# Turned halves in two PSUM banks, and five pieces of work in other places, in an eight-core decoder trunk

**Trace summary.** The page is one execution under the profiler, slowest core; times in us unless marked ns, Lnnn a source line. Parts: engine busy times, 40 slices in busy tenths (PEclk is TensorE's granted clock), DMA queues, the critical chain, the costliest instruction groups (busy, mean ns, idle before and its releaser), DMA issues.

```text
span 504.4 us, 6119 instructions; the slowest of 8 cores (498.7 to 504.4 us)
## 1 busy us (share of the span) xinstructions
PE 476.4 (94%) x2317; PEld 391.4 (78%) x2317; DVE 403.0 (80%) x379; ACT 352.3 (70%) x392; POOL 58.2 (12%) x61
## 2 busy tenths in 40 slices
PE   0989999999999989999999999989999999999984
PEld 0767888878889858888888788878888788888773
DVE  3666777774496489999979699998999799868772
ACT  4466777746753569877786799688778598675751
POOL 0034222242400013001011010200000020000000
PEclk9989999999999999999999999999999999999988
DMA  7981863666984589999999999999999999999801
GB/s 213 296 259 42 238 216 132 245 165 190 289 300 166 153 280 287 337 340 332 335 331 338 324 343 336 323 340 338 331 339 334 337 336 340 335 326 327 309 14 44
DMA packets 22734, 136.92 MB, mean 271 GB/s; under 512 B 2704, under 2 KB 3216, under 8 KB 8112
## 3 DMA queue, kind: packets, MB, share of 16 engines
q1 hardware_dynamic: 22432, 135.76, 82.3%
q0 software_dynamic: 272, 0.75, 0.5%
HBM read 135.98 MB, written 0.52 MB: 271 GB/s over the span
## 4 chain that ended last, share of the span: by engine, by line
PE 56%; issue 21%; DVE 12%; ACT 4%; DMA 3%; POOL 2%; SPq 1%; POOLq 0%; ACTq 0%; DVEq 0%
PE ps L438 17%; PE ps L440 16%; PE ps L439 16%; DVE low L418 7%; DMA xt_raw<-xt 3%; ACT high L413 1%; PE ps L701 1%; PE ps L859 1%; SPq L501 1%; PE ps L746 1%; DVE vstat L1457 1%; DVE xs_lo L1239 1%; DVE tb L1263 1%; DVE a_lo L1428 1%; ACT xs_hi L944 1%
## 5 line engine op out<-in xcount | busy, mean ns | idle before, releaser
L418 DVE TENSOR_TENSOR low<-raw,high 128x2048 fp32r<-128x2048 f32 x114 | 260.6, 2320 | 7.4 <-ACT high L413 7.2
L413 ACT ACTIVATE high<-raw 128x2048 fp32r<-128x2048 f32 x114 | 215.9, 1917 | 30.8 <-DMA raw<-w 20.8
L438 PE MATMUL ps<-high,a_hi 128*128 128x512 f32 (+1 forms) x352 | 138.3, 393 | 13.5 <-DVE low L431 11.5
L439 PE MATMUL ps<-low,a_hi 128*128 128x512 f32 (+1 forms) x352 | 135.0, 384 | 0.0
L440 PE MATMUL ps<-high,a_lo 128*128 128x512 f32 (+1 forms) x352 | 135.0, 384 | 0.0
L438 PEld LDWEIGHTS ps<-high,a_hi 128*128 128x128 f32 x352 | 66.9, 190 | 29.1 <-DVE low L431 12.3
L440 PEld LDWEIGHTS ps<-high,a_lo 128*128 128x128 f32 x352 | 66.8, 190 | 13.2
L439 PEld LDWEIGHTS ps<-low,a_hi 128*128 128x128 f32 x352 | 66.9, 190 | 12.0
L438 PE MATMUL ps<-high,ht_hi 128*128 128x512 f32 x136 | 55.4, 407 | 3.2 <-DVE ht_lo L1478 3.2
L439 PE MATMUL ps<-low,ht_hi 128*128 128x512 f32 x136 | 54.5, 400 | 0.0
L440 PE MATMUL ps<-high,ht_lo 128*128 128x512 f32 x136 | 54.4, 400 | 0.0
(11 more groups left out here) (181 smaller groups left out, 604.1 us busy)
## 6 DMA issues: line engine op xcount, KB each, us to landing
raw<-w SPq DMA_DIRECT2D x114, 1024.0 KB, 19.3
raw<-w SPq DMA_DIRECT2D x8, 512.0 KB, 11.5
xt_raw<-xt SPq DMA_DIRECT2D x7, 512.0 KB, 9.2
xr<-x SPq DMA_DIRECT2D x7, 512.0 KB, 5.5
xr<-x SPq DMA_DIRECT2D x7, 256.0 KB, 4.8
xt_raw<-xt SPq DMA_DIRECT2D x2, 256.0 KB, 6.7
h<-x SPq DMA_DIRECT2D x1, 512.0 KB, 17.9
mask_stage<-level_masks SPq DMA_DIRECT2D x1, 512.0 KB, 6.6
```

Source lines behind the costliest of these rows:

```text
L413: nc.scalar.activation(w_hi(u), w_raw(u), ACT.Copy).then_inc(hi_done, 1)
L418: nc.vector.tensor_tensor(w_lo(u), w_raw(u), f32(w_hi(u)), ALU.subtract).then_inc(lo_done, 1)
L438: pe.matmul(out, s_hi, m_hi, start=first, stop=False)
L439: pe.matmul(out, s_hi, m_lo, start=False, stop=False)
```

**Timings so far.**

| | us |
|---|---|
| time, median of 3 runs (lowest to highest) | 502.54 (501.45 to 502.57) |
| the profiled execution's own time | 506.17 |
| span of its slowest core, core 4 | 504.4 |
| spans of cores 0 to 7 | 501.4, 501.2, 498.7, 500.3, 504.4, 500.2, 500.9, 500.7 |
| core 4: TensorE, VectorE, ScalarE busy | 476.4, 403.0, 352.3 |
| core 4: DMA | 136.92 MB, 271 GB/s over the span |

**Task.**

```python
def swiglu(h, w_gate, w_up, w_down):
    return (jax.nn.silu(h @ w_gate) * (h @ w_up)) @ w_down

def gmlp_mixer(h, w_in, b_in, ln_g, ln_b, w_s, b_s, w_out):
    z = jax.nn.gelu(h @ w_in + b_in)
    u, v = z[..., :E], z[..., E:]
    v = layer_norm(v, ln_g, ln_b)
    vc = v.reshape(B, S // C, C, G, E // G)
    ws = w_s * jnp.tril(jnp.ones((C, C), dtype=w_s.dtype))
    sv = jnp.einsum('gts,bnsgc->bntgc', ws, vc) + b_s.T[None, None, :, :, None]
    return (u * sv.reshape(B, S, E)) @ w_out

def reference(x, ...):
    h = x
    for i in range(2):                        # i = 0: GLA, i = 1: gMLP
        y = rms_norm(h, norm_mix[i])
        y = gla_mixer(y, ...) if i == 0 else gmlp_mixer(y, ...)
        h = h + y
        h = h + swiglu(rms_norm(h, norm_ffn[i]), w_ffn_gate[i], w_ffn_up[i], w_ffn_down[i])
    return rms_norm(h, norm_final)
```

**Patch.**

- `turned_at`: the turned tiles go to the banks in pairs, tiles 0, 1 and 4, 5 to bank 6, tiles 2, 3 and 6, 7 to bank 7. `turned` counts pairs, and `turn_hi` and `turn_lo` wait for pairs instead of halves. For the second half ScalarE waits for the low parts of earlier pairs. As bank 7 is now written by the first turn too, the wait for the kept rows stands in front of that turn.
- GLA: the third output unit waits for the low parts of six turned tiles, the fourth for eight, instead of eight for both. Weight unit 15 is cut in two halves on VectorE, around `heads_normed(1)` and ahead of `turn_lo(0, 1)`; ScalarE cuts it before squaring the heads, and cuts unit 16 there too.
- Stage starts: two tiles of the first features product, not one, come before the second turn.
- SwiGLU ends: the second half of the third last unit's product comes behind the first half of the second last.
- End of `f1`: VectorE makes the low part of the last unit after the last hidden panel, not before.
- gMLP: the copy of a spread row at panel `u` 1 comes behind the first `vn_hi`, not behind the weight cuts ahead of it.

```diff
@@ -347,6 +347,10 @@
         def tile(t):
             return slice(t * P, (t + 1) * P)
 
+        def turned_at(kt):
+
+            return ps[:, 6 + kt % 4 // 2, tile(kt // 4 * 2 + kt % 2)]
+
         def half(i):
             return slice(i * BANK, (i + 1) * BANK)
 
@@ -742,9 +746,10 @@
 
             def turn(n, i, source):
 
-                for k in range(4):
-                    mm = pe.transpose(ps[:, 6 + i, tile(k)], source[:, tile(4 * i + k)], ident[:, :])
-                mm.then_inc(turned, 1)
+                for kt in range(4 * i, 4 * i + 4):
+                    mm = pe.transpose(turned_at(kt), source[:, tile(kt)], ident[:, :])
+                    if kt % 2:
+                        mm.then_inc(turned, 1)
 
             def rows_half(u, parts, i, first, last):
 
@@ -771,6 +776,7 @@
                     rows_half(u, parts, 1, False, at == len(rows) - 1)
                     if at == 0 and n < 4:
                         pe.wait_ge(h_added, 2 * n - 1)
+                        wait(pe, row_kept, SPREAD_BEFORE[MAIN[n - 1][0]])
                         turn(n, 0, h)
 
             def mixed(u):
@@ -799,8 +805,8 @@
             pe.wait_ge(y_done, 4)
             turn(0, 1, y)
             rows_half(out_units[1], mixed(out_units[1]), 1, False, False)
-            pe.wait_ge(a_lo_done, KT)
             for u in out_units[2:]:
+                pe.wait_ge(a_lo_done, 2 * (u - out_units[0]) + 2)
                 rows_half(u, mixed(u), 0, False, u == out_units[-1])
             second_halves([(u, mixed(u)) for u in out_units[2:]], 1)
 
@@ -829,12 +835,10 @@
 
 
                 a, b = (st.units[(phase,) + panel_of] for panel_of in order[:2])
-                features_product(phase, a, BANK, 2, range(0, 1))
+                features_product(phase, a, BANK, 2, range(0, 2))
                 pe.wait_ge(h_added, 2 * TURN[phase])
-
-                wait(pe, row_kept, SPREAD_BEFORE[phase])
                 turn(TURN[phase], 1, h)
-                features_product(phase, a, BANK, 2, range(1, KT // 2))
+                features_product(phase, a, BANK, 2, range(2, KT // 2))
                 features_product(phase, b, BANK, 3, range(0, KT // 2))
                 features_product(phase, a, BANK, 2, range(KT // 2, KT), phase != "m")
                 features_product(phase, b, BANK, 3, range(KT // 2, KT), phase != "m")
@@ -923,6 +927,8 @@
                             else:
                                 late.append((u, parts))
                                 rows_half(u, parts, 0, False, u == st.ends[phase] - 1)
+                            if item == "d2":
+                                rows_half(*late.pop(0), 1, False, False)
                     spread(phase, item, j, "after")
                 second_halves(late, TURN[phase] + 1)
 
@@ -1115,18 +1121,21 @@
             square_heads(0)
 
             def turn_hi(n, i):
-                act.wait_ge(turned, 2 * n + i + 1)
-                for k in range(4):
-                    nc.scalar.activation(a_hi[:, 4 * i + k, :], ps[:, 6 + i, tile(k)], ACT.Copy,
-                                         scale=column(GAIN[n] + 4 * i + k)).then_inc(a_hi_done, 1)
+                for kt in range(4 * i, 4 * i + 4):
+                    if kt % 2 == 0:
+                        act.wait_ge(turned, 4 * n + kt // 2 + 1)
+                        wait(act, a_lo_done, (KT * n + kt - 2) * i)
+                    nc.scalar.activation(a_hi[:, kt, :], turned_at(kt), ACT.Copy, scale=column(GAIN[n] + kt)
+                                         ).then_inc(a_hi_done, 1)
 
             turn_hi(0, 0)
             cut_hi(act, 14)
             keep_heads_state(1)
+            cut_hi(act, 15)
             square_heads(1)
-            cut_hi(act, 15)
-
-            cut_to = [st.gla]
+            cut_hi(act, 16)
+
+            cut_to = [st.gla + 1]
 
             def cuts(end):
                 while cut_to[0] < min(end, st.total):
@@ -1187,7 +1196,7 @@
                 turn_hi(n, 1)
                 norm_square(n)
                 for item, j in order:
-                    if (phase, item, j, "in") in SPREAD_AT:
+                    if (phase, item, j, "in") in SPREAD_AT and (item, j) != ("u", 1):
                         cuts(min(st.end(phase, item, j) + AHEAD - 1, st.ends[phase] + 2))
                         keep_row(phase, item, j, "in")
                     if st.count(phase, item, j):
@@ -1226,6 +1235,8 @@
                             act.wait_ge(vn_shifted, i + 1)
                             wait(act, sp_ready, i - 1)
                             nc.scalar.activation(vn_hi[:, i % 2, :], vt[:, i % 2, :], ACT.Copy).then_inc(vn_hi_done, 1)
+                            if i == 0:
+                                keep_row("m", "u", 1, "in")
             norm_square(4)
             act.wait_ge(n_rstd, 4)
             act.wait_ge(final_gained, 2)
@@ -1422,10 +1433,10 @@
 
             def turn_lo(n, i):
 
-                dve.wait_ge(a_hi_done, KT * n + 4 * i + 4)
-                for k in range(4):
-                    kt = 4 * i + k
-                    nc.vector.scalar_tensor_tensor(out=a_lo[:, kt, :], in0=ps[:, 6 + i, tile(k)], scalar=column(GAIN[n] + kt),
+                for kt in range(4 * i, 4 * i + 4):
+                    if kt % 2 == 0:
+                        dve.wait_ge(a_hi_done, KT * n + kt + 2)
+                    nc.vector.scalar_tensor_tensor(out=a_lo[:, kt, :], in0=turned_at(kt), scalar=column(GAIN[n] + kt),
                                                    in1=f32(a_hi[:, kt, :]), op0=ALU.mult, op1=ALU.subtract
                                                    ).then_inc(a_lo_done, 1)
 
@@ -1478,12 +1489,20 @@
                 nc.vector.tensor_tensor(ht_lo[:, n % 2, 0:tiles, :], ps[:, 6, 0:tiles * P].rearrange(
                     "p (k t) -> p k t", t=P), f32(ht_hi[:, n % 2, 0:tiles, :]), ALU.subtract).then_inc(ht_lo_done, 1)
 
+            def cut_lo_part(u, i):
+                dve.wait_ge(hi_done, u + 1)
+                part = nc.vector.tensor_tensor(w_lo(u)[:, unit_half(i)], w_raw(u)[:, unit_half(i)],
+                                               f32(w_hi(u)[:, unit_half(i)]), ALU.subtract)
+                if i == 1:
+                    part.then_inc(lo_done, 1)
+
             heads_normed(0)
             turn_lo(0, 0)
             cut_lo(dve, 14)
+            cut_lo_part(15, 0)
             heads_normed(1)
+            cut_lo_part(15, 1)
             turn_lo(0, 1)
-            cut_lo(dve, 15)
             cuts(st.gla + 1)
             add_residual(1, 0, st.gla)
             for phase, order in MAIN:
@@ -1508,7 +1527,8 @@
                                             f32(root_parts[:, 0:ROWS]), ALU.subtract).then_inc(root_made, 1)
                 for item, j in order:
                     if st.count(phase, item, j):
-                        cuts(min(st.end(phase, item, j) + AHEAD_LOW, st.ends[phase] + (1 if phase == "m" else 2)))
+                        ahead = 2 if (phase, item, j) == ("f1", "u", FJ - 1) else AHEAD_LOW
+                        cuts(min(st.end(phase, item, j) + ahead, st.ends[phase] + (1 if phase == "m" else 2)))
                     if item == "T":
                         panel_lo(phase, j, 4 if phase == "m" else WIDTHS[j] // P)
                     if phase != "m" and item == "u":
```

**After the run.** Change in run time: -1.0%.

The kernel after took 496.69 us (median, 496.55 to 497.48), the kernel before 502.38 us in the same comparison: a ratio of 0.9898 with a 95% interval of 0.9883 to 0.9913, 5.7 us less. In some executions one die ran at a lower granted clock and the kernel took over 2% longer; all times and ratios of this document leave those out. The forecast was 500.7 us with a range from 498.3 to 502.5: right in direction, and the gain was three times the size.

A forecast was written before the change was run, and what follows sets the result against it. The prediction took the weight stream as the limit in the last two thirds. It summed 1.3 us from the stream's hole and 0.5 us at the tail to 1.8 us off, 500.7 us, between 498.3 and 502.5.

The forecast's parts named there:

- TensorE's gain near 4 us: Whole kernel: waits of 1.00, 0.34 and 1.66 us plus small waits come off TensorE, near 4 us, no work added.
- That the weight stream takes back what TensorE gains after 190 us: After about 190 us: closed gaps mostly return as waiting before the last down products; over 2 us counted as absorbed.
- That the stream starts earlier and its hole from 182 to 186 us closes: DMA engines 0.52 busy there, a 1.9 us hole; TensorE arriving 1.0 + 0.34 us earlier closes about 1.3 us.
- What the GLA end gives: Gated attention's end: nearly all of a 1.00 us wait for turned tiles, and up to 0.34 us before the second turn.
- The 1.66 us in front of the row product of the gMLP: gMLP: TensorE's 1.66 us wait comes off, since the row copy no longer stands behind a weight cut.
- That making the last low part behind the last hidden panel gives 0.5 us at the tail: Kernel's end: the last unit's low part now comes behind the last hidden panel, counted as 0.5 us off.
- The end of `f0`: Not sized on its own: among the small waits that help bring the TensorE gain near 4 us.
- That TensorE would come early, stand over 2 us ahead of the last down products and fall to half its clock: Before the last down products: landings don't move, half speed for 3 us costs 1.5 us, 504.0 us; slower by over 0.3%: 0.07.

**Why the prediction was wrong in size.**

The main cause of the measured 5.7 us is on TensorE: the change closes 4.5 us of its waits on every core, and all of it reached the end. With the weight stream relieved in both kernels (half of each later weight unit not loaded), the time from the second turn of the GLA output to the end fell from 324.58 to 320.08 us, and the ratio to the kernel before from 0.9961 to 0.9859. With its full stream the kernel after took the same 320.08 us in the first comparison, so nothing was taken back there. Two parts make most of the 4.5 us, by what TensorE lost with each put back alone: the turned pairs with their two banks and waits 2.7 us, and the earlier low part of weight unit 15 1.4 us. The rest of the 5.7 us came with it in the first comparison: late weights made `f1`, from its second turn to its last product, 0.9 us longer in the median core before (94.97 against 94.04 us relieved), and not at all after, as all eight cores took 93.6 us.

The prediction had 1.8 us. It put TensorE's gain near 4 us, close to the measured 4.5, though its terms were sized otherwise and one gave nothing, so that sum is near in part by luck. The step that failed is the next one, that over 2 us of this would be absorbed by the weight stream.

- **That the weight stream takes back what TensorE gains after 190 us: the mechanism exists, its size was wrong for the measured comparison.** The prediction took over 2 of near 4 us as lost, since the DMA engines were busy for all of 195 to 475 us at 335 GB/s. In the first comparison nothing was lost: the stream was faster than the one that the prediction was read from, a 1 MB unit took 3.14 us to land and not 3.22, and no core waited for late weights in `f1`. On another chip the unit took 3.19 us; the same kernel's `f1` took 96.3 us in the median and the gain was 3.1 us (ratio 0.9939). That ratio on the 502.4 us of before would be 499.3 us, an estimate, and closer to the 500.7 us of the prediction: where the stream isn't faster, it does take back a part. Putting 2.7 us of TensorE's waits back there, with the turned halves in one bank, left the time as it was (0.9915, intervals overlap). So at the end of `f1` the slack of the stream, the time by which a weight lands before TensorE needs it, is about nothing, on one side or the other. A busy share of 1.00 did not tell which. The Trainium skill, Perfetto Trace Analysis, Identifying the Most-Contended Engine, says this of the DMA row: "16 DMA engines make occupancy misleading". The traces agree: share 1.00 went with 335 GB/s before and with 344 GB/s after in the same stretch (core 2, 200 to 250 us). The page goes by use of the HBM instead, with 358 GB/s a core as full (Engine Utilization).
- **That the stream starts earlier and its hole from 182 to 186 us closes: right, and counted 1.3 us.** The load behind the hole (unit 26) was issued 2.4 us earlier (180.3 us for 182.7, medians) and landed 1.6 us earlier (186.7 for 188.2). The last unit landed some 7 us earlier (473.0 for 480.3); most of that is the faster unit, not the hole. A late stream does cost: with that one load held back in the kernel after, to 184.2 us, it took 504.92 us, ratio 1.0012, the whole gain of that chip gone. The load landed at 190.7 us there, later than in the kernel before, so the run doesn't show what closing the hole gave.
- **What the GLA end gives: predicted 1.34 us, measured 2.09 us from the second turn of the GLA output to the first turn of `h`, and 1.08 us more between the two turns at the start of `f0`.** Both were sized too small, for three reasons. First, the idle time in a row is less than what was lost: the product behind the turned tiles had 1.00 us of idle, but it started 1.40 us after the product ahead of it, where 0.23 us is usual, so 1.17 us was lost. The Trainium skill, Perfetto Trace Analysis, Tensor Engine Instruction, says that the profiler estimates the end of a matmul, so that its duration is a model; start to start it isn't needed, and the trace bears that out here. Second, the prediction left out the wait for the low part of weight unit 15 (0.71 us start to start). VectorE made that part behind the turned tiles; put back there, the GLA end was 1.4 us longer. The pairs in two banks gave the other 0.7 us. Third, it left out a wait of 0.32 us for the low parts of the turned `h`, between the two turns on core 4. ScalarE makes the high parts of one pair while VectorE makes the low parts of the pair before it. The Trainium skill, PSUM — Partial Sum Buffer, PSUM bank collisions raise a hardware error, says that two engines must not touch the same bank and quadrant of 32 partitions at once, reads included, which is a reason for two banks; no run here shows such a collision.
- **The 1.66 us in front of the row product of the gMLP: gone, but replaced.** The gMLP, from the second turn at its start to the second turn at the start of `f1`, is only 0.6 us shorter. The row copy, moved in the kernel before with two parts that touch only the SwiGLUs, gave 0.27 us. Now TensorE loses 0.57 us at a later row product and 0.70 us to a low part at the stage's end. But the long wait had a second price that the prediction left out: on two of eight cores the clock fell behind it. Core 7 before, the wait in TensorE's timeline, and the stretch behind it:

```profile
330.84 0.49 PE L884 MATMUL ps<-row_parts,row_pick 128*128 128x512 f32 x1 [1.69 <-ACT ln_g L1161]
```

```profile
332.00:335.00 3.00, 3.00 (x10) 2.38 (x9) 3.00 (x4) 3.00 (x5) 0.00 (x0) 0.54 0.99 328
```

  The 0.54 is the granted clock of that stretch. It cost those cores 1.6 us (gMLP stretch 116.7 to 116.8 against 115.2 us). With the wait gone no core of the kernel after shows it there. But the kernel after with the old row copy kept a wait of 1.6 to 1.7 us, and no core's clock fell behind it either, so the wait does not always bring it. The time is that of the slowest core, so it counts where it falls on that one; here it didn't (core 4).
- **That making the last low part behind the last hidden panel gives 0.5 us at the tail: the number came out near, by luck, and the cause is another.** The tail, from the last product to the last instruction, is 0.4 us shorter (6.90 to 6.50). But with that part put back in the kernel after the tail stayed at 6.49 us, and with it moved in the kernel before the tail took 7.06 us. Nor did `f1` give anything with the stream relieved: 94.04 to 93.60 us, 0.44 us, is less than the feature tile of 0.68 us that left it. What differs is VectorE's start on the final gain behind the last residual, 0.46 us before and 0.10 us after, on all eight cores. Core 0, VectorE's timeline, before and then after:

```profile
494.46 0.69 DVE L1437 TENSOR_TENSOR h<-h,ps 128x512 f32<-128x512 f32 x1 [2.73 <-PE ps L440]
495.60 0.69 DVE L1558 TENSOR_TENSOR final_gain<-final_gain,h 128x512 f32<-128x512 f32 x1 [0.46 <-DVE h L1437]
```

```profile
488.20 0.69 DVE L1448 TENSOR_TENSOR h<-h,ps 128x512 f32<-128x512 f32 x1 [1.33 <-PE ps L444]
488.99 0.69 DVE L1578 TENSOR_TENSOR final_gain<-final_gain,h 128x512 f32<-128x512 f32 x1
```

  It is 0.10 us in every profiled kernel in which VectorE cuts weight unit 15 in two halves, and 0.46 or 0.47 us in every one in which it cuts it whole, over 300 us earlier. Why stays open.
- **The end of `f0`, which the prediction had among the small waits: 0.6 us.** It takes both the turned pairs and the early second half of the third last unit's product. With either alone `f0` took 96.87 or 96.86 us, no less than the 96.76 us of before; with both 96.17 us.
- **That TensorE would come early, stand over 2 us ahead of the last down products and fall to half its clock:** named as the way to the other side, and it happened, not in the first comparison, but with the unchanged kernel after on the other chip, where four of eight cores took 97.0 to 97.5 us for `f1`. The clock fell on two of them: core 0 stood 2.08 us and had a granted clock of 0.57 in the four microseconds around it. The other two waited 2.9 and 3.0 us in two waits, and their clock held. It cost part of the gain, not more than it.

What stays open is why a unit took 3.14 us to land in the profile after and 3.18 to 3.22 us (medians of the cores) in all others but the relieved ones. The kernel after repeated on another chip took 3.19 us, and its five executions there took 501.44 to 502.74 us, the four of the first comparison 496.55 to 497.48 us, which points at the chip. Which of the two chips is the usual one isn't known.

**What to carry to other kernels.**

Where one engine computes and a stream feeds it at nearly the same pace, a gap closed on the engine pays only up to the stream's slack at the last use. Measure that slack (load half of each unit, hold one load back), since a DMA share of 1.00 doesn't tell it. Count TensorE's losses from start to start between marks that both kernels have, and add the clock that can fall behind a wait (behind 1.7 us it did on some cores). At a stage end look at what the other engines do ahead of the turned tiles: at the GLA end moving a 2.3 us cut gave 1.4 us and the pairs 0.7 us. And put a part back before it gets the credit for a gain that came out as forecast.

**What the runs showed of the hardware that was not expected.**

- The stretches between marks repeat within 0.1 us over eight cores where no clock falls and no weight is late (the gMLP stretch of the kernel after took 114.55 to 114.61 us in the first profile), and their medians within 0.03 us on another chip; the scatter of the spans comes from the start, the late weights and the clock.
- Behind a wait of 1.7 us the granted clock stayed at 1.00 on six of eight cores and fell to about 0.5 for some 3 us on two, in the same kernel and execution. In two more traces of kernels with that wait it fell on two and on three cores, and in a third, with a wait of 1.6 to 1.7 us, on none.
- One load of 1 MB held back by 3.2 us cost 3.7 us: 1.55 us of it in the median core in the gMLP, some 150 us later, and 0.6 us in `f1`, 300 us later; the slowest core lost more.
- The same pair of VectorE instructions started 0.10 or 0.46 us apart, the same on all eight cores of an execution, in two groups of kernels that differ in how VectorE cut one weight unit over 300 us ahead of them. Why stays open.
